# Splitting weights into high and low parts by halves: six sets of 1024 numbers a row in place of three of 2048

### What is the reference?

```python
def expert_block(args):                       # 16 experts in each of two layers, w_gate and w_up 1024 x 512
    xb, e = args
    return (jax.nn.silu(xb @ w_gate[e]) * (xb @ w_up[e])) @ w_down[e]

# shared by the attention, cross-attention and feed-forward blocks: x is 256 x 1024
q = h @ wq                                    # columns of weights, 256 at a time
y = o @ wo                                    # rows of weights, 256 at a time
```

### Which lines change?

Each set of 2048 numbers a row becomes two of 1024. ScalarE and VectorE handle a unit in two instructions each. The halves of a unit are its two blocks of 128 columns (in products that take 256 columns of all rows) or its first and second half of row blocks. TensorE waits for each half by itself and records the end of its matmuls for each half; a half's buffer is written again when the matmuls of the half six before it have ended. A slot of the ring is freed by the low part of the second half. So that a half is used in one go, the loops of some products change order: products by rows run over row blocks outside and over tokens and column halves inside. How far ahead of TensorE each engine issues splits stays at three units. The core of the diff:

```diff
-NSPLIT = 3
+NHALF = 6
+HALF = SLOT // 2
...
-        for i in range(NSPLIT):
-            with nc.sbuf_tensor(f"parts{i}", [P, 2, SLOT], F32R) as part:
+        for i in range(NHALF):
+            with nc.sbuf_tensor(f"parts{i}", [P, 2, HALF], F32R) as part:
...
+        def halves_of(x, n):
+            if units[n]["by_columns"]:
+                return [x[:, :, i * P:(i + 1) * P] for i in range(2)]
+            k = x.shape[1] // 2
+            return [x[:, i * k:(i + 1) * k, :] for i in range(2)]
...
-                        sp.wait_ge(lo.sem, low_value(before["m"]))
+                        sp.wait_ge(lo.sem, 2 * before["m"] + 2)
...
-                pe.wait_ge(lo.sem, low_value(m))
-                return Split(*(parts[m % NSPLIT][:, i, 0:size].rearrange("p (k n) -> p k n", k=k) for i in range(2)))
+            def half(n, i):
+                u, w = new.units[n], whole(n)
+                k = w.shape[1] if u["by_columns"] else w.shape[1] // 2
+                if u["m"] is None:
+                    return w[:, :, i * P:(i + 1) * P] if u["by_columns"] else w[:, i * k:(i + 1) * k, :]
+                pe.wait_ge(lo.sem, 2 * u["m"] + i + 1)
+                part = parts[(2 * u["m"] + i) % NHALF]
+                return Split(*(part[:, q, :].rearrange("p (k n) -> p k n", k=k) for q in range(2)))
+
+            def half_taken(n, i):
+                new.units[n]["taken"][i] = sums.n
...
-            def to_tokens(w, src, nk, first, end, k0, *key):
-                for t in range(TT):
-                    for h in range(2):
-                        b = 2 * t + h
-                        if first:
-                            bank(b, *key, b)
-                        for k in range(nk):
-                            last = mm(banks[b][:, :], src[:, k0 + k, t * P:(t + 1) * P],
-                                      w[:, k, h * 512:(h + 1) * 512], first and k == 0, end and k == nk - 1)
...
+            def to_tokens(n, src, first, k0, *key):
+                for k in range(2):
+                    w = half(n, k)
+                    for t in range(TT):
+                        for h in range(2):
+                            b = 2 * t + h
+                            if first and k == 0:
+                                bank(b, *key, b)
+                            last = mm(banks[b][:, :], src[:, k0 + k, t * P:(t + 1) * P], w[:, 0, h * 512:(h + 1) * 512],
+                                      first and k == 0, False)
+                    last.then_inc(sums.sem, sums.up())
+                    half_taken(n, k)
...
                 def down(u):
...
-                    for j in range(2):
-                        w = weights("down", u, j)
+                    for c in range(4):
+                        if c % 2 == 0:
+                            unit = weights("down", u, c // 2)
+                        w = half(unit, c % 2)
                         for h, b in enumerate(bs):
...
-            def high_part(n):
+            def high_part(n, i):
...
-                elif m >= NSPLIT:
-                    before = [u for u in units if u["m"] == m - NSPLIT][0]
-                    sc.wait_ge(sums.sem, before["taken"])
-                eng.copy(p[:, 0, 0:size], w).then_inc(hi.sem, 1)
+                elif 2 * m + i >= NHALF:
+                    sc.wait_ge(sums.sem, units[split_units[m - NHALF // 2]]["taken"][i])
+                eng.copy(parts_of(n, i)[0], halves_of(in_ring(n), n)[i]).then_inc(hi.sem, 1)
...
-            def low_part(n):
+            def low_part(n, i):
...
-                ve.wait_ge(hi.sem, m + 1)
-                eng.tensor_tensor(p[:, 1, 0:size], w, p[:, 0, 0:size].bitcast(F32), ALU.subtract) \
+                high, low = parts_of(n, i)
+                ve.wait_ge(hi.sem, 2 * units[n]["m"] + i + 1)
+                eng.tensor_tensor(low, halves_of(in_ring(n), n)[i], high.bitcast(F32), ALU.subtract) \
                     .then_inc(lo.sem, 1)
```

More of the change, by code:

```diff
@@ L271, in build, with in_ring, parts_of @@
         units = [] if old is None else old.units
[L273 to L278, removed]
+        def halves_of(x, n):
[3 more added lines that the diff above has]
+            return [x[:, i * k:(i + 1) * k, :] for i in range(2)]
+        def in_ring(n):
+            _, k, c = units[n]["src"].shape
+            return ring[n % NSLOT][:, 0:k * c].rearrange("p (k n) -> p k n", k=k)
+        def parts_of(n, i):
+            k = halves_of(in_ring(n), n)[i].shape[1]
+            part = parts[(2 * units[n]["m"] + i) % NHALF]
+            return [part[:, q, :].rearrange("p (k n) -> p k n", k=k) for q in range(2)]
+        split_units = [n for n, u in enumerate(units) if u["m"] is not None]
         rowg = [("ln", 0, 0), ("ln", 0, 1), ("ln", 1, 0), ("ln", 1, 1)]
@@ L427, in s5_tiles @@
             m0 = 0 if old is None else old.counts["spare"]["m0"]
[L428 to L432, removed]
+            spare = [parts32[(2 * m0 + n) % NHALF] for n in range(NHALF)]
+            v.shc, v.shs = (spare[0][:, n * NT5 * NS5:(n + 1) * NT5 * NS5].rearrange("p (a b) -> p a b", a=NT5)
                             for n in range(2))
-            v.ws = [third[:, 1, n * 512:(n + 1) * 512].rearrange("p (a b) -> p a b", a=NT5) for n in range(2)]
-            v.wp = [third[:, 1, 1024 + n * 256:1280 + n * 256].rearrange("p (a b) -> p a b", a=G5)
-                    for n in range(2)]
+            v.ws = [spare[1][:, n * 512:(n + 1) * 512].rearrange("p (a b) -> p a b", a=NT5) for n in range(2)]
+            v.wp = [spare[1][:, 1024 + n * 256:1280 + n * 256].rearrange("p (a b) -> p a b", a=G5) for n in range(2)]
+            v.xm, v.xk = (spare[n][:, :].rearrange("p (a b) -> p a b", a=KD) for n in (2, 3))
+            v.xv = spare[4][:, :].rearrange("p (a b) -> p a b", a=TT)
             v.Y = SHARED[:, 2048:4096].rearrange("p (k t) -> p k t", k=KD)
@@ L492, in _ @@
                     if before["m"] is None:
-                        sp.wait_ge(sums.sem, before["taken"])
+                        sp.wait_ge(sums.sem, before["taken"][1])
                     else:
-                        sp.wait_ge(lo.sem, low_value(before["m"]))
+                        sp.wait_ge(lo.sem, 2 * before["m"] + 2)
                 dst = ring[n % NSLOT][:, 0:size].rearrange("p (k n) -> p k n", k=k)
@@ L513, in take, with whole @@
                 split_count[0] += split
-                new.units.append({"src": src, "m": m, "taken": 1, "rank": rank, "pick": pick})
+                new.units.append({"src": src, "m": m, "taken": [1, 1], "rank": rank, "pick": pick,
+                                  "by_columns": by_columns})
                 new.unit_at[key] = n
-                k, size = src.shape[1], src.shape[1] * src.shape[2]
                 if not split:
                     pe.wait_ge(slot_landed[n % NSLOT], 16 * (n // NSLOT + 1))
-                    return ring[n % NSLOT][:, 0:size].rearrange("p (k n) -> p k n", k=k)
-                pe.wait_ge(lo.sem, low_value(m))
-                return Split(*(parts[m % NSPLIT][:, i, 0:size].rearrange("p (k n) -> p k n", k=k) for i in range(2)))
+                return n
+            def whole(n):
+                _, k, c = new.units[n]["src"].shape
+                return ring[n % NSLOT][:, 0:k * c].rearrange("p (k n) -> p k n", k=k)
+            def half(n, i):
[8 more added lines that the diff above has]
+                new.units[n]["taken"][i] = sums.n
             def taken():
-                new.units[-1]["taken"] = sums.n
+                new.units[-1]["taken"] = [sums.n, sums.n]
             def bank(b, *key):
@@ L552, in transposes @@
                 last.then_inc(sums.sem, sums.up(*key))
-            def to_channels(w, src, nk, n_out, counter, *key):
-                for n in range(0, n_out, 2):
-                    b = next_bank(*key, n)
-                    for j in range(2):
-                        for k in range(nk):
[L560 to L564, removed]
@@ L566, in to_tokens, with to_channels @@
-            def to_tokens(w, src, nk, first, end, k0, *key):
-                for t in range(TT):
-                    for h in range(2):
-                        b = 2 * t + h
-                        if first:
-                            bank(b, *key, b)
-                        for k in range(nk):
-                            last = mm(banks[b][:, :], src[:, k0 + k, t * P:(t + 1) * P],
-                                      w[:, k, h * 512:(h + 1) * 512], first and k == 0, end and k == nk - 1)
[L576 to L580, removed]
+            def to_channels(n, src, counter, *key):
+                b = next_bank(*key, 0)
+                for j in range(2):
+                    w = half(n, j)
+                    for k in range(KD):
+                        last = mm(bank2(b)[:, j, :], w[:, k, :], src[:, k, :], k == 0, k == KD - 1)
+                    last.then_inc(sums.sem, sums.up(*((*key, 0) if j else ())))
+                    half_taken(n, j)
+                frees(b, counter, *key, 0)
@@ L587, in to_tokens_last @@
```

(116 more changed lines are left out.)

30 lines of the change are left out of this document (15 added, 15 removed).

### What does the profiler show before the change?

One profiled execution on the slowest core, in us unless ns is written; L12 is line 12 of the kernel. 1 busy time (PEld: TensorE's weight loads), 2 busy tenths in 40 slices (PEclk: granted clock), 3 DMA queues, 4 the chain that ended last, 5 costly groups with the idle time before them and its releaser, 6 DMA issues.

```text
span 3565.4 us, 40482 instructions
## 1 busy us (share of the span) xinstructions
PE 2996.4 (84%) x16192; PEld 2507.4 (70%) x16192; DVE 2159.2 (61%) x2876; ACT 1480.5 (42%) x1705; POOL 133.8 (4%) x175
## 2 busy tenths in 40 slices
PE   7888979998867778888678998899936788997898
PEld 6666667777656666676567987778923368996897
DVE  2233177777763467777755665546679934665566
ACT  0111035555622256656534545545520024553454
POOL 1000000000000000000000000000024400000000
PEclk9999989999988879999889998899967889998999
DMA  8444457787742257778543553335511133554353
GB/s 270 149 136 129 143 191 258 284 291 261 282 154 95 90 205 266 275 247 285 200 142 122 189 180 107 97 128 169 197 49 36 59 136 109 187 177 140 115 189 107
DMA packets 373484, 610.26 MB, mean 171 GB/s; under 512 B 9616, under 2 KB 232864, under 8 KB 373168
## 3 DMA queue, kind: packets, MB, share of 16 engines
q1 hardware_dynamic: 367328, 585.14, 48.2%
q0 software_dynamic: 5968, 22.53, 1.8%
HBM read 606.58 MB, written 1.05 MB: 170 GB/s over the span
## 4 chain that ended last, share of the span: by engine, by line
PE 64%; DVE 19%; issue 8%; ACT 7%; DMA 1%; POOL 0%; DVEq 0%; ACTq 0%; SPq 0%; POOLq 0%
PE bank L546 15%; PE bank L543 13%; PE bank L544 13%; PE bank L545 13%; DVE ARENA L1957 5%; PE bank L616 5%; ACT parts L1405 3%; DVE parts L1944 3%; DVE ARENA L1969 3%; DVE ARENA_R L1969 2%; ACT ARENA L1413 2%; PE bank L551 1%; PE bank L825 1%; PE bank L923 1%; PE bank L862 1%
## 5 line engine op out<-in xcount | busy, mean ns | idle before, releaser
L1944 DVE TENSOR_TENSOR parts<-ring,parts 128x2048 fp32r<-128x2048 f32 x448 | 1018.8, 2287 | 494.8 <-ACT parts L1405 494.5
L1405 ACT CAST parts<-ring 128x2048 fp32r<-128x2048 f32 x448 | 845.1, 1901 | 355.1 <-PE bank L545 287.0
L543 PE MATMUL bank<-ARENA_R,parts 128*128 128x256 f32 x2112 | 601.6, 285 | 59.4 <-DVE ARENA_R L1969 25.2
L544 PE MATMUL bank<-ARENA_R,parts 128*128 128x256 f32 x2112 | 598.9, 284 | 0.0
L545 PE MATMUL bank<-ARENA_R,parts 128*128 128x256 f32 x2112 | 598.0, 283 | 0.0
L543 PE MATMUL bank<-parts,ARENA_R 128*128 128x512 f32 x1184 | 490.5, 414 | 81.1 <-issue 29.1
L544 PE MATMUL bank<-parts,ARENA_R 128*128 128x512 f32 x1184 | 481.9, 407 | 0.0
L545 PE MATMUL bank<-parts,ARENA_R 128*128 128x512 f32 x1184 | 481.2, 406 | 0.0
L543 PEld LDWEIGHTS bank<-ARENA_R,parts 128*128 128x128 f32 x2112 | 406.8, 193 | 67.0 <-DVE ARENA_R L1969 28.0
L544 PEld LDWEIGHTS bank<-ARENA_R,parts 128*128 128x128 f32 x2112 | 406.9, 193 | 1.5
L545 PEld LDWEIGHTS bank<-ARENA_R,parts 128*128 128x128 f32 x2112 | 406.4, 192 | 0.0
(11 more groups left out here) (167 smaller groups left out, 3341.9 us busy)
## 6 DMA issues: line engine op xcount, KB each, us to landing
ring<-in_ffn_w_up SPq DMA_DIRECT2D x88, 1024.0 KB, 5.2
ring<-in_moe_w_gate SPq DMA_DIRECT2D x76, 1024.0 KB, 5.8
ring<-in_moe_w_up SPq DMA_DIRECT2D x76, 1024.0 KB, 6.8
ring<-in_moe_w_down SPq DMA_DIRECT2D x76, 1024.0 KB, 5.0
ring<-in_w_ada SPq DMA_DIRECT2D x56, 1024.0 KB, 5.1
ring<-in_ffn_w_down SPq DMA_DIRECT2D x44, 1024.0 KB, 4.9
ring<-in_xa_wkv SPq DMA_DIRECT2D x32, 1024.0 KB, 5.7
ring<-in_a_w_in SPq DMA_DIRECT2D x16, 1024.0 KB, 5.5
```

What stands on the lines that cost most here:

```text
L543: eng.matmul(o, l.hi, r.hi, start=start, stop=False)
L544: eng.matmul(o, l.hi, r.lo, start=False, stop=False)
L1405: eng.copy(p[:, 0, 0:size], w).then_inc(hi.sem, 1)
L1944: eng.tensor_tensor(p[:, 1, 0:size], w, p[:, 0, 0:size].bitcast(F32), ALU.subtract) \
```

### How long did it take before?

| | before |
|---|---|
| time, median of 3 runs | 3567.54 us (3566.39 to 3567.66) |
| the profiled execution's own time | 3567.24 us |
| its span in the trace | 3565.4 us |
| TensorE busy | 2996.4 us, 84% |
| VectorE busy | 2159.2 us, 61% |
| ScalarE busy | 1480.5 us, 42% |
| share of the 16 DMA engines in the main queue | 48.2% |

### Faster or slower?

Run time went down by 0.74%.

The changed kernel takes 3539.79 us (3539.40 to 3541.49, 4 runs) against 3566.97 us for the kernel before, a ratio of 0.9926 with a 95% interval of 0.9914 to 0.9939: 27.2 us faster.

A forecast was written before the change was run, and what follows sets the result against it. The prediction saw room in TensorE's holes in the expert stretches, where weights pass through cast, then subtraction. From 3567.0 us it took off 47 us (45% of 104), less about 5 us fixed cost: 3525 us, between 3475 and 3562.

The forecast's parts named there:

- That the feed-forward stretches could gain little: Feed-forward stretch: TensorE is busy 185.08 of 190 us, so preparing weights sooner can bring little there.
- That the gain lies in the two expert layers: Two mixture-of-experts stretches: TensorE is busy 436.76 of 505 and 398.21 of 475 us, leaving 145 us of holes.
- That the fixed cost would be 0.10 and 0.04 us a unit: VectorE and ScalarE: halves add 0.10 and 0.04 us a unit, 43 and 17 us over 448 units, mostly in slack.
- That about 45% of 104 us, 47 us, would be gained ahead of the cost: Last-ending chain: 56 casts and 47 subtractions each paying a half would save 104 us; 45% of it counted on.
- That much of the gain would meet the next wait: Engine queues keep their order, so much of the 104 us meets the gated product, transposes or another engine's queue.
- The way to the other side: Expert stretch: VectorE's queue, busy 374 of 505 us, sets the pace and takes the added cost; about 3580 us, slower 0.17.

### Why was the prediction right in direction and range, and wrong in place?

The prediction was 3525 us, between 3475 and 3562, and faster at 0.75. The kernel took 3539.8 us against 3567.0: faster, inside the range, with 27 us gained where 42 were forecast.

The main cause of the measured outcome is a balance. Splitting alone, with twice the casts and subtractions (and the changed loop orders) but no overlap and no finer start or release, takes 3589.8 us, 23.3 us slower than the kernel before. Letting the first subtraction run beside the second cast takes 33.3 us off that by itself (3556.5 us), letting TensorE start and free by halves 28.6 us by itself (3561.2 us), and both together 50.0 us (3539.8 us). The two together bring 11.9 us less than their sum; in the feed-forward blocks alone it is 11.8 less, where the first of the two already removes every stop of TensorE.

Point by point:

- *That the feed-forward stretches could gain little, because TensorE is busy 185 of 190 us in one of them.* This step failed. The hole was small but stood in each of four blocks: they went from 764.1 to 747.7 us together, 16.4 of the 27.8 us in the traces, and in the first block TensorE is busy all of its 186.55 us. There, cast and subtraction take turns with VectorE's other work, a turn (from the start of the cast to the end of the subtraction) went from 4.22 to 3.42 us, and with the overlap alone the blocks take 746.6 us. The five microseconds left of those 190, once in each of four blocks, should have been a term of the sum.
- *That the gain lies in the two expert layers, with their 145 us of holes.* This failed as well: they went from 944.9 to 942.3 us. With the split alone they take 960.3 us, so 18.0 us were gained there and 15.4 paid. The holes of TensorE in these layers were mostly waits for other things than weights: in the second layer 19.8 of 73.0 us were waits for weights. These fell to 10.6 us, and the waits for the gated product of an expert rose from 23.6 to 31.3.
- *That the fixed cost would be 0.10 and 0.04 us a unit, about 5 us of it on the path.* This term was mis-sized: by mean durations two halves cost 0.151 us more on VectorE and 0.189 on ScalarE, and splitting alone lost 23.3 us where 5 were put on the path. In busy time the 448 units cost 32.3 us more on VectorE, less than the 43 of the forecast, and 45.7 on ScalarE, far more than its 17. The rows of 512 columns from which the price was worked out are means over several forms: ScalarE's 504 ns over nine, of which 128x512 alone took 632, and VectorE's 643 over two, of which 128x512 took 691. With 632 and 691 ns the same working gives 0.21 and 0.16 us a unit. And the cost does not all hide in slack: in an expert pass over 64 rows in place of 128, ScalarE's casts stand in front of a copy that the gated product needs, and there the time from ScalarE's activation to the end of the gated product grew from 6.39 to 6.57 us, in the mean of the 18 such passes.
- *That about 45% of 104 us, 47 us, would be gained ahead of the cost.* Counted from the kernel that is only split, 50.0 us were gained. The size came out near by luck: in the traces 22.2 us lie in the feed-forward blocks, where little was expected, 18.0 in the experts, where the gain was looked for, and 13.5 in the rest.
- *That much of the gain would meet the next wait, because the order of the queues stays.* This was right, and one such wait is now known. In an expert pass over 64 rows ScalarE casts two coming units before it copies half of the up product, which VectorE needs for the gated product. With whole units the subtraction that VectorE does meanwhile hides this (it waits 0.16 us for the copy); with the overlap it is done early and VectorE stands 1.14 us. Moving the second unit's cast behind the copy takes the changed kernel to 3516.2 us, the kernel before only to 3559.8 us: the halves are worth 43.6 us with the move and 27.2 without it.
- *The way to the other side, that VectorE's queue sets the pace in the experts and the cost lands on it, 3580 us.* The cost did land in the experts when only the overlap was left of the change: they took 957.2 us against 944.9 in the kernel before. That VectorE's queue sets the pace there is not shown; in the passes over 64 rows VectorE stood and waited for ScalarE's queue. The whole program did not become slower.

What stays open: how the 23.3 us divide between the additional instructions, the changed loop orders and TensorE's clock, and the 8.8 us that came from outside the expert and feed-forward stretches, which were not traced to single waits. The granted clock was 0.917 in the trace before and 0.913 in that of the split alone, which had 30 us more at 1.2 GHz, the lower of the two levels. As matmuls that began 117 ns apart at 2.4 GHz began 213 ns apart there, an estimate of what this took is at most some 13 us; the other runs of the split alone had 0.914 and 0.915, so less. In the second expert layer the clock went from 0.94 to 0.93 with the change, 64.9 us at the lower level in place of 51.2, by the same estimate at most some 6 us. Whether the change has a part in that is not shown.

### What carries over to other kernels?

Cutting the pieces of a chain over several engines has three separate effects: each piece's fixed cost, the overlap of one engine's second piece with the next engine's first, and earlier starts and releases downstream; here they were +23, -33 and -29 us, and the last two overlap. Look for the gain where engines take turns and one stands while the other works, also in stages that look full when they recur many times, and expect only the cost where an engine works its pieces back to back (here four half casts took 3.87 us and two whole ones 3.69). When the piece in front becomes shorter, look at what stands in line behind it in the other engine's queue: the same move of one copy brought 6 us before the change and 24 after it.

### What did the runs show that was not expected?

A feed-forward block with 2.75 us of TensorE idle time (191.55 less 188.80) became 5.0 us shorter when the idle time went. TensorE's busy time fell too, from 188.80 to 186.55 us for the same 1322 matmuls: part of the stop is hidden in it. Around the block's four stops the starts of two matmuls lay 0.53, 0.88, 1.49 and 1.21 us apart in place of 0.11, 0.24, 0.11 and 0.24 in the changed kernel, and the first matmul after a stop took some 390 or 500 ns in place of 280 or 400; that is 3.8 us. The block also began with some 26 matmuls 213 ns apart, at half the clock (1.2 GHz), before they came 117 ns apart, at 2.4 GHz; in the changed kernel with some 14, since the granted clock had fallen 3.5 us ahead of the block's first matmul there and 1.1 us ahead of it before. That is 12 x 0.097 = 1.2 us; whether the change has a part in it is not shown. And two half instructions back to back take less than twice one: 2.36 us for two subtractions of 1219 ns, 1.98 us for two casts of 1045 ns, so the fixed cost is smaller in a full queue (0.07 and 0.08 us a unit over a whole one) than by single durations.
